# A relative-position bias built as eight rows and copied 128 times from memory to memory

### Which function is being tuned?

```python
REL_BUCKETS, NSA_HEADS = 32, 8

def rel_bucket(dist):
    n = jnp.maximum(dist, 0)
    exact = REL_BUCKETS // 2
    nf = jnp.maximum(n, 1).astype(jnp.float32)
    log_b = exact + (jnp.log(nf / exact) / math.log(REL_MAX_DIST / exact)
                     * (REL_BUCKETS - exact)).astype(jnp.int32)
    return jnp.where(n < exact, n, jnp.minimum(log_b, REL_BUCKETS - 1))

# in nsa_attention, for the queries t of a block
bias_c = rel_table[rel_bucket(t[:, None] - cmp_end[None, :])]
lc = lc + bias_c.reshape(Q_BLOCK, nc, G, HPG).transpose(2, 3, 0, 1)
```

### Which lines change?

One matmul with the whole table (33 x 8) as weights makes the eight rows on eight partitions, one copy brings them to SBUF, and GpSimd stores them to a new tensor in memory (12 KB). A second DMA, memory to memory, writes them 128 times into the scratch tensor; the shifted load is as before. GpSimd waits for each of these transfers before it issues the next.

```diff
-        rep_rows = room(14336, H, RW)
+        bias_row = room(14336, RW, parts=H)
...
             def bias_toeplitz():
                 pe.wait_ge(bias_dma, 32)
-                for h in range(H):
-                    if h >= 2:
-                        pe.wait_ge(bias_out, h - 1)
-                    pe.matmul(misc[h % 2][:, 0:RW], table[:, h:h + 1].to_broadcast([33, P]), onehot,
-                              start=True, stop=True).then_inc(bias_rows, 1)
+                pe.matmul(misc[1][0:H, 0:RW], table, onehot, start=True, stop=True).then_inc(bias_rows, 1)
...
             def bias_toeplitz():
-                for h in range(H):
-                    dve.wait_ge(bias_rows, h + 1)
-                    dve.tensor_copy(rep_rows[:, h, :], misc[h % 2][:, 0:RW]).then_inc(bias_out, 1)
+                dve.wait_ge(bias_rows, 1)
+                dve.tensor_copy(bias_row, misc[1][0:H, 0:RW]).then_inc(bias_out, 1)
...
-                dve.wait_ge(bias_done, 32)
+                dve.wait_ge(bias_done, 48)
...
-            gp.wait_ge(bias_out, H)
-            gp.dma_start(t["scratch"], rep_rows).then_inc(bias_done, 16)
+            gp.wait_ge(bias_out, 1)
+            gp.dma_start(t["bias_row"], bias_row).then_inc(bias_done, 16)
             gp.wait_ge(bias_done, 16)
+            gp.dma_start(t["scratch"], t["bias_row"].unsqueeze(0).to_broadcast([P, H, RW])).then_inc(bias_done, 16)
+            gp.wait_ge(bias_done, 32)
...
+    t["bias_row"] = nc.dram_tensor("bias_row", (8, 384), F32).ap()
     t["scratch"] = nc.dram_tensor("bias_scratch", (P, 8, 384), F32).ap()
```

### What does the profiler show before the change?

One profiled execution on the slowest core, in us unless ns is written; L12 is line 12 of the kernel. 1 busy time (PEld: TensorE's weight loads), 2 busy tenths in 40 slices (PEclk: granted clock), 3 DMA queues, 4 the chain that ended last, 5 costly groups with the idle time before them and its releaser, 6 DMA issues.

```text
span 2580.3 us, 33062 instructions
## 1 busy us (share of the span) xinstructions
PE 2454.5 (95%) x13556; PEld 2027.7 (79%) x13556; DVE 1429.4 (55%) x2057; ACT 1158.3 (45%) x1634; POOL 14.8 (1%) x46
## 2 busy tenths in 40 slices
PE   6999999899999989998999999999999989998998
PEld 3777778788878777887887887678888878767887
DVE  3222222746655566666666367466666655755665
ACT  4211222625533335445445368444454445863444
POOL 0000000000000000000000000000000000000000
PEclk8999999999999999999999899999999999999999
DMA  7654222313431224554555534345545554334453
GB/s 277 241 237 179 98 82 94 123 61 131 162 115 66 82 82 142 194 190 153 180 190 180 215 137 147 115 147 184 192 166 194 192 178 180 131 115 149 172 193 131
DMA packets 57621, 399.63 MB, mean 155 GB/s; under 512 B 7761, under 2 KB 8273, under 8 KB 9984
## 3 DMA queue, kind: packets, MB, share of 16 engines
q1 hardware_dynamic: 52704, 383.80, 40.8%
q10 hardware_dynamic: 3688, 9.02, 1.0%
q0 software_dynamic: 1088, 4.77, 0.5%
HBM read 394.95 MB, written 2.62 MB: 154 GB/s over the span
## 4 chain that ended last, share of the span: by engine, by line
PE 87%; DVE 6%; ACT 4%; DMA 1%; issue 1%; POOL 0%; ACTq 0%; SPq 0%; DVEq 0%
PE pair L460 81%; DVE ring_parts L1995 1%; DMA ring<-in_stream 1%; PE pair L771 1%; PE pair L566 1%; DVE ring_parts L1987 1%; PE pair L1191 1%; ACT mix_high L1386 1%; PE pair L1163 1%; PE pair L754 1%; PE pair L907 1%; ACT arena L1346 1%; PE pair L1177 0%; ACT arena L1365 0%; PE pair L971 0%
## 5 line engine op out<-in xcount | busy, mean ns | idle before, releaser
L460 PE MATMUL pair<-xT_parts,ring_high 128*128 128x512 f32 x2112 | 745.6, 395 | 3.6 <-DVE xT_parts L1978 3.6
L460 PE MATMUL pair<-xT_parts,ring_parts 128*128 128x256 f32 (+2 forms) x2448 | 695.1, 299 | 17.1 <-DVE ring_parts L1995 10.8
L1987 DVE TENSOR_TENSOR ring_parts<-ring,ring_high 128x2048 fp32r<-128x2048 f32 x198 | 453.6, 2292 | 169.9 <-ACT ring_high L1374 169.9
L460 PEld LDWEIGHTS pair<-xT_parts,ring_parts 128*128 128x128 f32 (+1 forms) x2448 | 462.2, 189 | 67.6 <-issue 25.7
L460 PEld LDWEIGHTS pair<-xT_parts,ring_high 128*128 128x128 f32 x2112 | 383.9, 188 | 79.8 <-issue 4.4
L1374 ACT ACTIVATE ring_high<-ring 128x2048 fp32r<-128x2048 f32 x198 | 378.3, 1912 | 96.0 <-DMA ring<-in_stream 95.9
L1418 ACT ACTIVATE arena<-pair 128x512 f32<-128x512 f32 x110 | 66.0, 600 | 308.4 <-PE pair L460 308.4
L1995 DVE TENSOR_TENSOR ring_parts<-ring,mix_high 128x2048 fp32r<-128x2048 f32 x68 | 153.7, 2286 | 76.0 <-ACT mix_high L1386 75.6
L460 PE MATMUL pair<-ring_parts,xT_parts 128*128 128x512 f32 (+1 forms) x448 | 176.8, 395 | 0.9 <-DVE rows L2201 0.9
L460 PE MATMUL pair<-mix_high,xT_parts 128*128 128x512 f32 (+1 forms) x576 | 173.7, 385 | 0.0
L460 PE MATMUL pair<-ring_parts,g_high 128*128 128x512 f32 x440 | 171.4, 390 | 0.0
(11 more groups left out here) (359 smaller groups left out, 3944.3 us busy)
## 6 DMA issues: line engine op xcount, KB each, us to landing
ring<-in_stream SPq DMA_DIRECT2D x338, 1024.0 KB, 4.8
xn<-in_mods SPq DMA_DIRECT2D x14, 1024.0 KB, 6.6
arena<-in_mods SPq DMA_DIRECT2D x14, 1024.0 KB, 8.6
arena<-in_bT ACTq DMA_DIRECT2D x1, 1536.0 KB, 7.0
bias_scratch<-arena POOLq DMA_DIRECT2D x1, 1536.0 KB, 6.0
X<-in_x ACTq DMA_DIRECT2D x1, 1024.0 KB
X<-in_ctx ACTq DMA_DIRECT2D x1, 1024.0 KB
arena<-in_bT ACTq DMA_DIRECT2D x1, 1024.0 KB, 8.4
```

The costliest lines, as they stand in the source:

```text
L460: m = pe.matmul(o, l, r, start=start, stop=stop)
L1987: dve.tensor_tensor(out=ring_r[:, slot].rearrange("p a b -> p (a b)"), in0=w, in1=high[:, slot, :], op=ALU.subtract).then_inc(low_ready, 1)
```

### How long did it take before?

| | |
|---|---|
| time, median of 3 runs | 2575.93 us (2575.83 to 2580.81) |
| profiled execution | 2582.05 us, span 2580.3 us |
| TensorE, matmuls | busy 2454.5 us, 95% of the span |
| VectorE | 1429.4 us, 55% |
| ScalarE | 1158.3 us, 45% |
| GpSimd | 14.8 us, 1% |
| chain that ended last | TensorE 87%, VectorE 6%, ScalarE 4%, DMA 1% |
| mean granted TensorE clock | 0.975 of full |

### What happened to the run time?

The edit hardly moved the run time (-0.4%).

The changed kernel takes 2566.69 us (median of 6 runs, 2565.28 to 2571.26) against 2576.45 us for the kernel before in the same runs (2575.83 to 2580.81). The ratio is 0.996, 95% interval 0.9949 to 0.9971: the medians differ by 9.76 us, and the interval allows 7.5 to 13.1 us. The profiled execution took 2571.26 us with a span of 2569.5 us.

The account below looks back on a forecast made before the run. The prediction took the kernel to be bound by TensorE's order where the change acts. Removing 9.28 us of bias passes and giving back 0.6 us to the clock made -8.7 us: 2567.2 us, range 2562.5 to 2572.5.

Parts of the forecast that it names:

- seven of eight streams of 384 columns left TensorE's path: Bias stage between last split and projections: all 10.61 us lie on the path, and 9.28 us of them are removed.
- the sum: Whole time: -9.28 us for the removed passes plus 0.6 us given back by the clock, -8.7 us in all.
- One head's worth stays: Bias stage on TensorE: two of sixteen passes stay, 10.61 / 8 = 1.33 us.
- narrower weights save nothing: Remaining bias product: narrower weights do not shorten its 1.33 us, since 384 columns still stream.
- The VectorE copies did not matter: Bias stage: the copies ran beside the products and no longer matter; no size of their own was given.
- What the clock gives back: Projections after the bias: 2 to 4 us at 0.50 against 2.3 before, up to 1 us more, 0.6 taken.
- The transfers are off the path: GpSimd's store, copy and load: they end near 1440 us, while TB is first read after 1500 us.
- the prediction's way to slower: Ring loads beside the memory-to-memory copy: three chunks come some 5 us late each, giving 2582 us; chance of slower 0.04.
- The ring load further on: Load at 1462 us in the chain, 5.12 us long: starts when TensorE frees its slot, so moves ahead with TensorE.

### Why was the prediction right, and where it was off?

**The main cause: seven of eight streams of 384 columns left TensorE's path.** TensorE was the bound, and the bias stage stood in its order between the last split (VectorE's last piece of the activations, which releases TensorE) and the projections. The stage fell from 10.61 to 1.44 us and the projections started 9.16 us sooner; the median fell by 9.76 us, from 2576.45 to 2566.69. With the one product issued eight times in a row the stage was 10.40 us long, and the ratio to the kernel before was 1.0002 (0.999 to 1.0013). With the new transfers behind the eight old products it was 1.0004 (0.9994 to 1.0013). So the products alone restore the whole time. With the transfers alone the way from the last split to the end of the trace stayed what it was, 1165.0 us against 1164.9, where the changed kernel took 1154.1.

**How near the number came is partly luck.** The prediction had 8.7 us less, and 9.76 were measured, inside its range; but the interval of the measurement alone runs from 7.5 to 13.1 us, and in the traces two errors of the sum cancel, as told below.

**One head's worth stays: right.** The prediction divided 10.61 by 8 and left 1.33 us; it took 1.44. That narrower weights save nothing was right too: the stage with 8 columns of weights eight times is 0.2 us shorter than with 128. The Trainium skill, TensorE: Matmul & The Clock Gate, section Back-to-back issue gap, gives the gap of an isolated matmul at the lower clock as N/1.2 ns, with N the streamed columns and no term for the width of the weights. The traces agree that the width hardly matters (10.40 us against 10.61), but not in the size: for 384 columns the page's formula gives 320 ns, an estimate, and these float32 passes started 640 ns apart.

**The VectorE copies did not matter: right.** They ran beside the products, and with eight products kept and seven copies taken away the stage was 10.40 us instead of 10.61 and the time that of before.

**What the clock gives back: right in kind, too small in size.** The prediction had the projections run at the lower clock for 2 to 4 us after the change and took 0.6 us for it. It was about 5.0 us, from 1416.9 us to 1421.9; before, it had been 2.6 us, not the 2.3 that the prediction took. The 192 projections took 25.35 us against 24.29, 1.06 us more, where the prediction had 0.6. That was the mis-sized term of the sum. It is no chance of one trace: with the new transfers behind the old products the 192 took 24.32 us, and with one product and the transfers moved away 25.38. At the full clock throughout, with three dense products put into TensorE's wait ahead of the last split and the bias transfers moved away, they took 23.14 us, so the low clock cost the projections 1.15 us before and 2.21 us after. The 10.6 us of products had been run at the granted 0.50 and had absorbed most of the slow time; when they went, the dense projections met more of it.

**What the clock did at the next wait: missing from the prediction.** Ahead of the third group of projections TensorE waits 2.83 us in both traces. Soon after, the clock fell in the kernel before (7.57 us for 49 matmuls) and not in the changed one (6.03 us), which is 1.54 us more of gain. So at the start of that group the lead is 8.10 us, less than the predicted 8.7, and at the start of the fourth it is 9.70. Whether this goes with the change or is chance stays open. The three traces with eight products all show the slow group (7.55 to 7.57 us), after waits of 2.83 to 3.1 us. Of the five with one product, three show 6.03 us after the same wait, and the two slow ones, with the idle time filled (7.55 us) and with the copy made twice (8.31 us), had waited longer, 4.48 and 3.82 us.

**The low clock at the bias came from TensorE's idle time.** With three dense products in the 2.8 us of idle time ahead of the last split the granted clock stayed 1.00 and the bias product took 0.81 us instead of 1.44, in both traces taken with this filling. In all six traces without it the clock fell: in five before the bias products, and in the one with the copy made twice only some 2 us after the split, when the one product (0.81 us) was done. The Trainium skill, TensorE: Matmul & The Clock Gate, section What's actually happening, calls the lower clock the default state, which activity releases. The filled traces agree in that the clock stayed at full; but the eight bias products kept TensorE busy for 10.57 of 10.60 us, and the clock did not rise from 0.50 in them.

**The transfers are off the path: right for the changed kernel, but without much room.** The prediction had them end near 1440 us; they ended near 1435.4, with 8.6 us for the copy and 6.7 for the load where it had used 6.0 and 8.0. They do slow the ring loads beside them, from a median of 4.7 us to 6.3, the mechanism of the prediction's way to slower. In the changed kernel that cost no time that shows: with the transfers moved hundreds of us ahead, the way from the last split to the third group stayed 31.5 us, and the time 2566.62 us. But when the filled idle time let TensorE come some 2.8 us sooner there, a ring load of 7.40 us stood in the way and took 1.6 us of it back; with the transfers moved away the same stretch fell from 30.3 to 28.7 us. With the copy made twice a ring load of 6.73 us stood in the chain, and the fourth group of projections started 56.7 us after the last split instead of 54.75. The bias transfers are not the only cause of long ring loads: with them moved away one of 6.45 us still stood in the chain, after the third group. The ring load further on moved ahead with TensorE, from 1462.73 to 1453.10 us, as predicted. The Trainium skill, DMA: Bandwidth & Descriptors, section Queues, rings and completion order, says that a DMA engine takes turns between the queues that have work, packet by packet. The lengthening of loads on one queue by a copy on another agrees with that (4.7 to 6.3 us), though no run here looked at single packets.

### What carries over to other kernels?

A matmul whose weights are one column repeated 128 times, once for each head, spends its time on streaming the same columns again. Make all heads in one product and leave the replication to a transfer, if the consumer is far enough behind: here 9.2 us of the bounding engine were bought with 1.5 MB more to read from memory. Before you count the slow clock as part of a stage's price, look at who comes next: part of the slow time does not go with the stage but moves to what follows it, here 1.06 us. And measure a saving of some microseconds between two milestones in the chain as well as in the whole time, since a gain at one place (the held clock) can be spent in the next wait (the ring load) without showing.

### What did the runs show of the hardware?

- Part of the scatter of the times is the clock. In the profiled execution of the kernel before, the last split ended at 1415.39 us, in that of the kernel with the new transfers alone at 1410.52, although both run the same work up to there. Some 3.1 of the 4.9 us arise between 446 and 543 us, where the lead grows from 0.6 to 3.7 us. From 527 to 535 us the granted clock was 0.57 in the one (first) and 1.00 in the other (second), and TensorE shows as busy all the time in both, from 510 us on. So idle time just before is not the only thing that a fall can follow:

```profile
527.00:535.00 8.00, 8.00 (x22) 5.91 (x21) 3.14 (x8) 2.82 (x8) 1.07 (x4) 0.57 0.00 0
```
```profile
527.00:535.00 8.00, 8.00 (x36) 6.35 (x35) 2.57 (x7) 4.11 (x9) 1.07 (x4) 1.00 0.11 14
```

- Equal idle times do not make equal clocks: the same wait of 2.83 us ahead of the third group was followed by 0.50, from 0.9 us on, in the kernel before and by 1.00 in the changed one.
- The sixteen recorded passes of the eight narrow products start 0.64 us apart at the granted 0.50 (first at 1415.2, last at 1424.8 us). A product alone, up to the next matmul, takes 1.44 us at the lower clock and 0.81 at the full one, so the stage does not quite halve.
- A copy of 1536 KB from a 12 KB source within memory landed in 8.6 us, and in 7.8 us in the first of the two copies of the kernel that makes it twice; the store of the same 1536 KB from SBUF had taken 6.0. Both ran beside ring loads, so this is no clean price of either.
